# Three transformer blocks on one core: norm chains interleaved, low parts on GpSimd, values first, a fourth high buffer, shared modulation turns

**Trace summary.** One profiled execution on the slowest core, in us unless ns is written; L12 is line 12 of the kernel. 1 busy time (PEld: TensorE's weight loads), 2 busy tenths in 40 slices (PEclk: granted clock), 3 DMA queues, 4 the chain that ended last, 5 costly groups with the idle time before them and its releaser, 6 DMA issues.

```text
span 2061.6 us, 39782 instructions
## 1 busy us (share of the span) xinstructions
PE 1844.8 (89%) x16802; PEld 1537.0 (75%) x16802; DVE 1100.0 (53%) x1671; ACT 904.6 (44%) x1448; POOL 216.2 (10%) x214
## 2 busy tenths in 40 slices
PE   5899879899888889999996999799979999679997
PEld 3777658778777778888886776698877677569985
DVE  1457565465555554324435766565445674556863
ACT  3326545344332353223325356565342465346652
POOL 0000034425253000000000200010000000000210
PEclk9999889999998989999998999899989999789998
DMA  8332233222231222333233420355544434245543
GB/s 272 94 123 90 91 112 105 85 84 84 84 105 64 82 82 82 102 102 93 91 102 72 124 81 28 107 182 187 192 131 155 152 103 139 72 132 164 184 156 110
DMA packets 201375, 237.16 MB, mean 115 GB/s; under 512 B 14347, under 2 KB 158573, under 8 KB 201197
## 3 DMA queue, kind: packets, MB, share of 16 engines
q1 hardware_dynamic: 195856, 227.33, 34.7%
q10 hardware_dynamic: 5341, 7.30, 1.0%
HBM read 233.56 MB, written 1.05 MB: 114 GB/s over the span
## 4 chain that ended last, share of the span: by engine, by line
PE 75%; DVE 11%; ACT 7%; issue 2%; POOL 2%; DMA 1%; SPq 1%; ACTq 1%; DVEq 0%; POOLq 0%
PE bank L1412 18%; PE bank L1413 17%; PE bank L1414 17%; PE bank L1604 9%; ACT window L2473 2%; DVE window L1906 2%; PE bank L1592 2%; PE bank L1571 2%; PE bank L1583 2%; PE bank L1463 1%; PE bank L1611 1%; SPq L2934 1%; PE bank L1789 1%; ACT arena L2538 1%; PE bank L1575 1%
## 5 line engine op out<-in xcount | busy, mean ns | idle before, releaser
L1412 PE MATMUL bank<-window 128*128 128x512 f32 (+1 forms) x2152 | 768.6, 357 | 64.8 <-DVE window L1955 27.8
L1413 PE MATMUL bank<-window 128*128 128x512 f32 (+1 forms) x2152 | 754.1, 350 | 0.0
L1414 PE MATMUL bank<-window 128*128 128x512 f32 (+1 forms) x2152 | 753.8, 350 | 0.0
L1412 PEld LDWEIGHTS bank<-window 128*128 128x128 f32 x2152 | 419.6, 195 | 131.1 <-DVE window L1906 32.4
L1906 DVE TENSOR_TENSOR window<-arena,window 128x2048 fp32r<-128x2048 f32 (+1 forms) x164 | 371.4, 2265 | 272.3 <-ACT window L2473 270.4
L2473 ACT ACTIVATE window<-arena 128x2048 fp32r<-128x2048 f32 (+3 forms) x292 | 377.1, 1291 | 198.3 <-PE bank L1414 121.4
L1414 PEld LDWEIGHTS bank<-window 128*128 128x128 f32 x2152 | 419.0, 195 | 50.9
L1413 PEld LDWEIGHTS bank<-window 128*128 128x128 f32 x2152 | 420.2, 195 | 48.1 <-issue 0.2
L2473 ACT ACTIVATE arena<-bank 128x256 f32<-128x256 f32 (+1 forms) x298 | 127.0, 426 | 370.7 <-PE bank L1414 134.9
L1604 PE MATMUL bank<-arena 64*64 64x64 f32 (+1 forms) x5888 | 218.1, 230 | 18.9 <-DVE arena L1398 10.5
L1604 PEld LDWEIGHTS bank<-arena 64*64 64x64 f32 x5888 | 204.8, 139 | 35.4 <-DVE arena L1398 12.2
(11 more groups left out here) (286 smaller groups left out, 1668.1 us busy)
## 6 DMA issues: line engine op xcount, KB each, us to landing
arena<-in_w_ff SPq DMA_DIRECT2D x64, 1024.0 KB, 5.3
arena<-in_w_ada SPq DMA_DIRECT2D x48, 1024.0 KB, 5.7
arena<-in_w_in SPq DMA_DIRECT2D x23, 1024.0 KB, 5.1
arena<-in_w_ffn_up SPq DMA_DIRECT2D x22, 1024.0 KB, 5.1
arena<-in_w_ffn_down SPq DMA_DIRECT2D x10, 1024.0 KB, 5.1
arena<-in_w_in_even SPq DMA_DIRECT2D x9, 1024.0 KB, 5.5
arena<-in_w_out SPq DMA_DIRECT2D x8, 1024.0 KB, 5.1
arena<-in_w_in_odd SPq DMA_DIRECT2D x8, 1024.0 KB, 5.3
```

The costliest lines, as they stand in the source:

```text
L1412: e.matmul(o, rr(l[0]), rr(r[0]), start=start, stop=False)
L1413: e.matmul(o, rr(l[0]), rr(r[1]), start=False, stop=False)
L1414: return e.matmul(o, rr(l[1]), rr(r[0]), start=False, stop=stop)
```

**Timings so far.**

| what | value |
|---|---|
| median of 3 runs | 2057.84 us (2055.41 to 2064.58) |
| profiled execution: its own time, span | 2063.38 us, 2061.6 us |
| mean granted TensorE clock | 0.943 |
| TensorE products busy (PE) | 1844.8 us, 89% |
| VectorE, ScalarE, GpSimd busy | 1100.0, 904.6, 216.2 us |
| chain of work that ended last | PE 75%, DVE 11%, ACT 7%, issue 2%, POOL 2% |
| distance of two products of 512 columns at full clock (1301.63 to 1301.86) | 0.23 us |
| split of a weight chunk, 128x2048, on VectorE | 2265 ns each |
| an operation of two 128x2048 tiles on GpSimd | 5560 ns each |

**Task.**

```python
def modulate(h, gain, shift, scale):
    return rms_norm(h, gain) * (1 + scale) + shift
...
for i in range(DEPTH):                       # first part
    ml = jnp.split(s_lat @ w_ada[i] + b_ada[i], 6, axis=-1)
    mc = jnp.split(s_ctx @ w_ada[i] + b_ada[i], 6, axis=-1)
    u_lat = modulate(h_lat, g_pre_mix[i], ml[0], ml[1])
    ...
    h_lat = h_lat + ml[2] * rms_norm(o_lat, g_post_mix[i])
    f_lat = sqrelu_mlp(modulate(h_lat, g_pre_ff[i], ml[3], ml[4]), w_ff1[i], w_ff2[i])
    h_lat = h_lat + ml[5] * rms_norm(f_lat, g_post_ff[i])
...
h = rms_norm_2(x, norm_mix_w[layer])         # second part
proj = h @ w_in[layer]
q_nsa, kv_nsa, g_nsa, q_ret, k_ret, v_ret, g_ret, g_merge = jnp.split(proj, split_at, axis=-1)
```

**Change tried.**

- The norm chains of successive token blocks are interleaved step by step, for two blocks as for four: the residual of a block stands right after its gated output block, its square and scaling one block later. The chain of the last two blocks is left over (`ends`) and woven into the next projection, and the gating of an output block is a step of its own.
- All rows are scaled on VectorE; the low parts of the second half of a block go to GpSimd, and so does the split of the second weight chunk after an output projection.
- A fourth high buffer lies in a scratch area and is lent in stretches in which that is unused; the high buffers take turns in one list.
- The last block begins with its first values chunk, token block 0 first, ahead of the queries. The loads of constants of the last two mixers are issued later.
- Four modulation chunks add into one bank (the vectors' columns are shifted by two for each), so one copy and one turn serve four chunks.

```diff
@@ buffers
+    HIGH.append(extra[:, 0:2048])
+    turns = [0, 1, 2]
+    early = []
+    def lend(name):
+        high_free[3] = tuple(stage(name))
+        turns.insert(1, 3)
+    def back():
+        turns.remove(3)
...
-                i = high_at[0] % 3
-                high_at[0] += 1
+                i = turns.pop(0)
+                turns.append(i)
...
-                plan.insert(early[0], ("split", key))
+                n, w.pool = early.pop(0)
+                plan.insert(n, ("split", key))
@@ modulation
-        take("mod", i, s)
+        if s % 4 == 0:
+            take("mod", i, s // 4)
         step("mod", i, s)
-        give("mod", i, s)
+        if s % 4 == 3:
+            order_of_turn.append((i, s // 4))
+            step("rows", i, s // 4)
+            give("mod", i, s // 4)
...
-                t = e.matmul(u.b[q:q + 32, 0:256], SV[:, k, :], w.v[:, k, :], start=k < 4, stop=k >= 4)
+                t = e.matmul(u.b[q:q + 32, 0:256], SV[:, k, 6 - 2 * g:38 - 2 * g], w.v[:, k, :], start=g == 0 and k < 4, stop=g == 3 and k >= 4)
@@ output projection, last half
                     for m in range(ntok):
                         step("out", name, c, y - 1, (m,))
-                        if then and m > 1:
-                            next(then[m - 2])
+                        last, before = [then[i:i + 1] if i >= 0 else () for i in (m - 1, m - 2)]
+                        on_by(before, 1)
+                        on_by(last, 1)
+                        on_by(before, 2)
                         step("out", name, c, y, (m,))
-                        if then and m > 1:
-                            next(then[m - 2])
-                            next(then[m - 2])
                         step("out block", name, c, m)
+                        on_by(last, 1)
+                        if gate:
+                            step("out gate", name, c, m)
                         give("out", name, c, m)
-                        if then:
-                            last = then[m - 1] if m == ntok - 1 else iter(())
-                            next(last, None)
-                            for _ in range(3):
-                                next(then[m])
-                                next(last, None)
+                        on_by(then[m:m + 1], 1)
+                        if then and not m:
+                            early.append((len(plan), True))
...
-        trailing[:] = then[-1:]
-        if ntok == 2:
-            trail()
+        trailing[:] = [ends(*then[-2:])] if then else []
+    def ends(a, b):
+        on_by([a, b, a, a, b], 1)
+        yield
+        on_by([b], 1)
+        yield
+        on_by([b], 2)
+        yield
@@ feed-forward
+                if j == 0 and n == 256:
+                    trail()
...
-                    step("ff1 half", i, 0, (0, 1, 2))
+                    step("ff1 half", i, 0, (0,))
+                    trail(1)
+                    step("ff1 half", i, 0, (1, 2))
@@ start of the last block
-    step("second start")
+    def values_gates(nm, j, c0, between):
+        for k in range(2):
+            take(nm, j, k)
+        for y in range(2):
+            cols((nm, j, y), W_2, c0 + j * 512, 512, y * 4, 4)
+        for k in range(2):
+            for y in range(2):
+                step("vg", nm, j, y, k)
+                if not k:
+                    between()
+            give(nm, j, k)
+    trail(1)
+    values_gates("vr", 0, 2328, lambda: trail(1))
+    trail()
...
+    step("second start")
@@ VectorE: scaling of rows, low parts
-            e.tensor_scalar(scaled_rows(k, 0), rows_of(k, 0), RS[:, k, 2:3], None, MUL).then_inc(*ve.tick(at("scaled rows", T, k, 0)))
+            for q in (0, 4):
+                e.tensor_scalar(scaled_rows(k, q), rows_of(k, q), RS[:, k, 2:3], None, MUL).then_inc(*ve.tick(at("scaled rows", T, k, q)))
...
+            if not q:
...
@@ GpSimd
+        def x_lo(T, k, q):
+            if q:
+                lo, hi = [a[:, 4:8, k * 128:k * 128 + 128] for a in (X.lo, X.hi)]
+                gp.wait_ge(gp.last(), at("x hi", T, k, 4))
+                e.tensor_tensor(rr(lo), lo, rr(hi, F32), SUB).then_inc(*gp.tick(at("x lo", T, k, 4)))
+        def split(key):
+            w = chunks[key]
+            if w.pool:
+                raw = w.ap[:, 0:w.n]
+                gp.wait_ge(gp.last(), w.rounded)
+                e.tensor_tensor(rr(raw), raw, rr(w.high, F32), SUB).then_inc(*gp.tick(w.ready))
```

More of the change, by code:

```diff
@@ L20, in program @@
             WIN.append(under.enter_context(nc.sbuf_tensor(f"window{i}", [128, 2048], F32R)))
+        under.enter_context(nc.sbuf_tensor("beyond", [128, AREA - len(WIN) * 2048], F32R))
+        over_extra = under.enter_context(nc.sbuf_tensor("window_extra", [128, 2048], F32R))
     arena = ctx.enter_context(nc.sbuf_tensor("arena", [128, AREA], F32))
     extra = ctx.enter_context(nc.sbuf_tensor("extra", [128, 3584], F32))
+    extra_name = extra[:, :].tensor.name
     banks = [ctx.enter_context(nc.psum_tensor(f"bank{i}", [128, 512], F32)) for i in range(8)]
@@ L141, in rr @@
     def rr(a, dt=None):
-        c = a.offset % AREA
+        of_extra = a.tensor.name == extra_name
+        size = 3584 if of_extra else AREA
+        c = a.offset % size
         span = sum((n - 1) * step for step, n in list(a.ap)[1:])
-        assert c // 2048 == (c + span) // 2048 < len(WIN), (c, span)
-        w = WIN[c // 2048][:, :]
+        assert c // 2048 == (c + span) // 2048 < (1 if of_extra else len(WIN)), (c, span)
+        w = (over_extra if of_extra else WIN[c // 2048])[:, :]
         if dt is not None:
@@ L150, in rr @@
         ap[0][0] = w.ap[0][0]
-        return bass.AP(tensor=w.tensor, offset=(a.offset // AREA) * 2048 + c % 2048, ap=ap)
+        return bass.AP(tensor=w.tensor, offset=(a.offset // size) * 2048 + c % 2048, ap=ap)
     class Pair:
@@ L175, in program @@
     RS = sb(4, 4)
-    SV = sb(8, 32)
+    SV = sb(8, 38)
     arow = [sb(256), sb(256)]
-    sel = sb(2)
+    sel = sb(8)
     tiny = sb(64)
@@ L247, in chunk @@
             w.v = Pair(w.high.rearrange("p (k f) -> p k f", k=nk), v)
-            if early[0] is None:
+            w.pool = False
+            if not early:
                 step("split", key)
             else:
-                plan.insert(early[0], ("split", key))
-        here()
+                n, w.pool = early.pop(0)
+                plan.insert(n, ("split", key))
+                early[:] = [(n + 1, q) for n, q in early]
+        if not early or whole and len(early) == 1:
+            here()
     def here():
-        early[0] = len(plan)
+        early[:] = [(len(plan), False)]
     def cols(key, W, c0, n, k0=0, nk=8, whole=False):
@@ L363, in col, with turn_rows @@
         return VC[:, r + j:r + j + n]
-    order_of_mod = []
+    order_of_turn = []
     def mod(i, s):
         cols(("mod", i, s), I["w_ada"][i], s * 256, 256, whole=True)
-        take("mod", i, s)
-        order_of_mod.append((i, s))
+        if s % 4 == 0:
+            take("mod", i, s // 4)
         step("mod", i, s)
-        give("mod", i, s)
[L376 to L379, removed]
+        if s % 4 == 3:
+            order_of_turn.append((i, s // 4))
+            step("rows", i, s // 4)
+            give("mod", i, s // 4)
+    def turn_rows(i, g):
+        take("turn", i, g)
+        step("turn", i, g)
+        give("turn", i, g)
     def modulation(i, f0=0, f1=24):
-        prev = None
         for s in range(f0, f1):
             mod(i, s)
-            if prev is not None:
-                turn_row(i, prev)
-            prev = s
+            if s % 4 == 0 and s > f0:
+                turn_rows(i, s // 4 - 1)
             yield
-        turn_row(i, prev)
+        turn_rows(i, f1 // 4 - 1)
     norms = {}
@@ L426, in x_ready @@
     def x_ready(T, ks):
-        return [at("x lo", T, k, 4) for k in ks]
+        return [at("x lo", T, k, q) for k in ks for q in (0, 4)]
     def spread_(key):
@@ L489, in out_proj, with on_by @@
                     step("out block", name, c, m)
+                    if gate:
+                        step("out gate", name, c, m)
                     give("out", name, c, m)
-        trailing[:] = then[-1:]
-        if ntok == 2:
-            trail()
+        trailing[:] = [ends(*then[-2:])] if then else []
+    def on_by(gens, n):
+        for g in gens:
+            for _ in range(n):
+                next(g)
+    def ends(a, b):
[5 more added lines that the diff above has]
+        yield
     def trail(n=3):
@@ L527, in program @@
     del live[NSLOT:]
-    high_free[:] = ring_free[NSLOT:]
+    high_free[0:3] = ring_free[NSLOT:]
     take("vc", 1)
@@ L901, in conditions @@
             yield
-            turn_row(i, f)
+            if f % 4 == 3:
+                turn_rows(i, f // 4)
             yield
@@ L934, in program @@
     O_e = sb(4, 1024)
+    lend("recurrence")
     gains(0, "g_pre_ff", 4, 1)
@@ L1014, in program @@
     qD, kD, vD = sb(4, 256), sb(2, 512), sb(4, 128)
-    step("odd start")
```

(67 more changed lines are left out.)

18 lines of the change are left out of this document (7 added, 11 removed).

**Estimate beforehand.** The prediction took TensorE to bound the kernel, standing still while token blocks pass one after another through the norm chains. Terms 9 + 16 + 2 + 20 = 47 us, taken as 43, gave 2015 us, between 1990 and 2043.

**Effect.** The kernel needs nearly the same time, 0.39% less.

The changed kernel takes 2053.26 us (median of 14 runs, 2046.81 to 2059.27); the kernel before, run beside it, 2061.78 us (median of 14). The ratio is 0.9961 with a 95% interval of 0.9949 to 0.9973: faster by 8.5 us, where 43 were forecast. The profiled execution took 2053.2 us, with a span of 2051.4.

The account below looks back on a forecast made before the run.

Parts of the forecast that it names:

- merged turns: Modulation rows: 36 of 48 transpositions go; three quarters of products and idle is 53 us, much hidden, so 20 us counted.
- values put first: Before the second mixer: block 0's values (24 products, 5.5 us) run under block 1's chain; 7 us saved, 2 by clock.
- What goes to GpSimd adds under a microsecond per block on the tail: Work moved to GpSimd was to add under a microsecond per block at the chain's end; no term in the sum.
- the way in which the kernel could come out slower: GpSimd's low parts and splits come last at every transition, holding VectorE up, and recurrence starves; near 2075 us; slower 0.07.
- The other half of that way: In the recurrence: the modulation's bank, held across four products, starves it; part of the slower case near 2075 us.
- The 48 us of turns: TensorE's products for the modulation turns before the change: 192 of 0.251 us, of which three quarters were to go.
- The 22.5 us of waiting: TensorE's idle time for the copies ahead of the modulation turns before the change; three quarters were to go.
- Transitions with four blocks: Before the odd mixer and the first feed-forward: 8 us each, by earlier residuals, first weight splits ahead, and the clock.
- first weight splits done ahead on the fourth buffer: Before the odd mixer and first feed-forward: one of three reasons given for 8 us at each; no size of its own.
- Second feed-forward: Before the second feed-forward, where nothing fills the wait: 2 us gained.

**Why the prediction was wrong.**

The main cause: the work given to GpSimd lengthens the very chains that the change was to shorten, by holding up VectorE and, for the low parts, also by being slower there. With low parts and weight splits put back on VectorE, and nothing else altered, the kernel takes 2035.2 instead of 2053.3 us, a ratio of 0.9876 (0.9851 to 0.9901) to the kernel before; with the splits alone put back it takes 2043.9 us. So 18 of the 35 us that were missing from the forecast of 43 are GpSimd's, about half by the split and half by the low parts. TensorE never waits for a split of GpSimd itself, so what the split cost is VectorE's delay; for the low parts no run separates the delay of VectorE from their own length. The other shortfalls are in the merged turns and in the values put first.

- "What goes to GpSimd adds under a microsecond per block on the tail" is the step that failed, and the sum has no term for GpSimd at all. The price on the tail itself holds: at the end of the chain ahead of the second feed-forward the last two low parts take 1.96 us with one of them on GpSimd and 1.42 us with both on VectorE. What it had wrong is that the engines were taken for independent. A pair of scalings on VectorE, 0.88 us when alone, took 3.49 us under a GpSimd split of 4.57 us and 1.71 us under a low part; for the rows of the first pair TensorE stood idle 2.65 us, and 0.97 us with the splits back on VectorE. Of the twelve scalings that began under an operation of GpSimd in the changed kernel, ten ended 0.28 us after that operation ended, and the two that began in its last 0.16 us took their usual time. The Trainium skill, "SBUF — State Buffer", section "Who interferes with whom", says that VectorE and GpSimd share a pair of SBUF ports as an exclusive lock, that tensor_scalar, the operation of these scalings, can run in a mode that takes this pair, and that whoever issues first keeps it for the whole instruction. By that rule the scalings would end just behind GpSimd's operation; the trace agrees.
- The forecast did name GpSimd's work holding up VectorE as the way in which the kernel could come out slower, but gave that a chance of 0.07, as if the cost came entire or not at all. It came in part: 18 of the some 27 us that the change gains without it. The other half of that way, the recurrence starved by a bank held across four products, didn't come: the recurrence ended 7.8 us earlier.
- Merged turns, forecast 20 us: the recurrence ended 7.8 us earlier, and 7.9 us later again when the turns alone were undone; the whole kernel was then only 2.8 us slower, with intervals that overlap. The mechanism was right, the size was not. The 48 us of turns add up records that overlap: they kept TensorE busy for 31.8 us before and 8.0 us after. The 22.5 us of waiting count each wait for products and for weight loads: the products waited 10.4 us, and 8.0 us of waiting remain, at 47 us, ahead of the recurrence. From 245 us to near the recurrence's end (401 and 393 us long) TensorE's busy time fell by 14.9 us (353.0 to 338.1), but its idle time rose by 6.9 us (48.0 to 54.9): there the recurrence's own waits took the place of turns, as the forecast had allowed for.
- Values of block 0 ahead of the queries, forecast 9 us: no gain that can be seen. With GpSimd out of the way the kernel takes 2035.2 us with and 2039.0 us without, at ratios of 0.9876 and 0.9883 whose intervals overlap almost wholly; with GpSimd's work kept it was 2053.3 with and 2049.6 without. The first twelve of block 0's products fill a wait, but stand ahead of block 1's transposes and run at 0.4 us apiece instead of 0.23, so block 1's chain lets its products start 5.2 us later (19.3 instead of 14.1 us after the feed-forward's last product), which is about what was filled (24 products, some 5.5 us at 0.23 us each).
- Transitions with four blocks, forecast 16 us: 9.3 us in the changed kernel (2.8 from the recurrence's end to the gate rows of the first feed-forward, 6.5 from there to the odd mixer's first scores), and 15.6 to 21.9 us in the three kernels with GpSimd's share back on VectorE. So without GpSimd the size was about right, in part by luck: the reason given for part of it, first weight splits done ahead on the fourth buffer, was wrong. Without buffer and early split, and with GpSimd's share on VectorE, the gain there is still 17.1 us and the kernel takes 2036.3 us.
- Second feed-forward, forecast 2 us gained: 4.1 us lost, of which 2.3 came back without GpSimd. With two blocks the second chain is one dependent line after the last product, and weaving the first one in shortens nothing: from the last to the next product it was 13.76 us before, 17.13 us in the changed kernel and 14.79 us without GpSimd.

**What to carry to other kernels.**

Work that goes from VectorE to GpSimd off a busy stage is not free for VectorE: look which of its operations without a PSUM operand fall under GpSimd's, and whether they stand in a chain that TensorE waits for. An operation of VectorE whose time differs between places in one trace, at one shape, may be a wait in disguise, as the scalings of 0.49 and 3.09 us here. And what is put into a gap of an engine's list should not stand ahead of the next link of the chain that made the gap.

**What the runs showed of the hardware.**

How sharply the wait depends on the operands wasn't expected. VectorE in the recurrence of the kernel after:

```profile
443.68 0.69 DVE L2170 TENSOR_TENSOR arena<-arena,bank 128x512 f32<-128x512 f32 x1
444.41 1.36 DVE L2285 TENSOR_TENSOR arena<-arena 128x512 f32<-128x512 f32 x1
445.80 1.37 DVE L2287 TENSOR_SCALAR arena<-arena 128x512 f32<-128x512 f32 x1
447.20 0.69 DVE L2289 TENSOR_TENSOR arena<-arena 128x512 f32<-128x512 f32 x1
```

And GpSimd in the same stretch:

```profile
443.95 1.27 POOL L1454 TENSOR_TENSOR arena<-arena 128x512 f32<-128x512 f32 x1
445.30 1.59 POOL L1456 TENSOR_TENSOR arena<-arena 128x512 f32<-128x512 f32 x1
```

The first operation, with one operand in PSUM (bank), runs beside GpSimd in its usual 0.69 us. The second, same shape with both operands in SBUF, begins 0.46 us after GpSimd's first and ends 0.55 us after that has ended (444.41 + 1.36 against 443.95 + 1.27); the last, with GpSimd silent, takes 0.69 us. In the whole trace 20 operations of the first form (its result and one operand in SBUF, the other in PSUM) began under GpSimd; all of them took 0.69 us, as the 56 others did. Of those with both operands in SBUF 22 began under GpSimd: the eight that began 0.48 us or more before its end took 1.03 to 1.72 us and ended 0.55 us after it, and the 14 that began in its last 0.09 us took 0.69 us. GpSimd waits too: its second operation takes 1.59 us where 1.27 is usual, with VectorE's held operation still running when it begins. The same section of the Trainium skill, "SBUF — State Buffer", says that an operation of VectorE with two SBUF inputs contends with one of GpSimd that reads SBUF, and that one with at most one, outside its two-port modes, doesn't; the rows here agree.
